# A hybrid decoder step: the order of the input projection's products, transposes and copies

### Which function is being tuned?

```python
for l in range(DEPTH):
    h = rms_norm(x, norm_mix[l])
    # h @ w_in, 3604 columns: fox q,k,v (768) | fox f (4) | dilated q,k,v (768) | delta q,k,v (1536) | b, a (16) | z (512)
    fox_qkv, fox_f, dil_qkv, delta_qkv, delta_b, delta_a, delta_z = jnp.split(h @ w_in, offsets, axis=-1)
    fox_logf = log_sigmoid(fox_f + b_fox_f)
    conv = sum(padded[:, i:i + T] * conv_w[i] for i in range(4))      # over delta_qkv
    q, k, v = split(silu(conv))
    beta, g = sigmoid(b), -exp(a_log) * softplus(a + dt_bias)
    ...   # three kinds of attention, w_out, residual, then the expert retrieval and its residual
```

### Which lines change?

The second part of each layer is untouched. In the projection TensorE's order, with it the order of the weight chunks, of the bank plan, of ScalarE's copies, of VectorE's steps and of GpSimd's stores, becomes: first values (`fv`) tile by tile between the norm's transposes; the three convolution groups; the convolution's transposes with other products between them; dilated values (`dv`); the keys' transposes (`ktok`); b and a; z. VectorE applies the norm's gain tile by tile, and computes the gates after the convolution instead of before.

```diff
-        CHUNKS = [(512, 260), (3076, 528), (0, 512), (772, 512), (1284, 256), (1540, 512), (2052, 512), (2564, 512)]
-        LASTUSE = [("fv", 2), ("z", 2), ("pT", 3), ("pT", 7), ("dv", 2), ("pT", 11), ("pT", 15), ("pT", 19)]
+        CHUNKS = [(512, 260), (1540, 512), (2052, 512), (2564, 512), (0, 512), (772, 512), (1284, 256), (3076, 528)]
+        LASTUSE = [("fv", 2), ("pT", 11), ("pT", 15), ("pT", 19), ("pT", 3), ("pT", 7), ("dv", 2), ("z", 2)]
...
     TensorE, project
-                for t in range(3):
+                for t in range(2):
                     norm_transposes(l, "xT_mix", 0, xn[:, t % 2, :], t)
+                w_wait(pe, l, 0)
+                bk.wait_out(pe, l, "xT_mix", 1)
+                token_rows(l, "fv", 0, 0, 0, 260)
+                norm_transposes(l, "xT_mix", 0, xn[:, 0, :], 2)
+                bk.wait_out(pe, l, "xT_mix", 3)
+                token_rows(l, "fv", 1, 0, 0, 260)
                 crow_loaded.wait(pe, l, 1)
                 transposes(l, "csT", 0, 0, [crow[0:24, c * P:(c + 1) * P] for c in range(12)])
                 bk.wait_out(pe, l, "xT_mix", 5)
-                w_wait(pe, l, 0)
-                for t in range(3):
-                    token_rows(l, "fv", t, 0, 0, 260)
-                w_wait(pe, l, 1)
+                token_rows(l, "fv", 2, 0, 0, 260)
+                feature_rows(l, 1, 8)
+                feature_rows(l, 2, 12)
+                feature_rows(l, 3, 16)
+                conv_rows(l, 0)
+                feature_rows(l, 4, 0)
+                conv_rows(l, 1)
+                for i in range(3):
+                    for c in range(4 * i, 4 * i + 4):
+                        bk.wait_out(pe, l, "pT", 8 + c)
+                    transposes(l, "craw", i, 0, [cT[:, c, SEQ:SEQ + 59] for c in range(4 * i, 4 * i + 4)])
+                feature_rows(l, 5, 4)
+                conv_rows(l, 2)
+                w_wait(pe, l, 6)
                 for t in range(3):
-                    token_rows(l, "ba", t, 1, 0, 16)
-                    token_rows(l, "z", t, 1, 16, 512)
-                feature_rows(l, 2, 0)
-                feature_rows(l, 3, 4)
-
+                    token_rows(l, "dv", t, 6, 0, 256)
                 for t, (n0, r) in enumerate(TILES):
...
                     transposes(l, "ktok", t, 0, [...])
-                w_wait(pe, l, 4)
+                w_wait(pe, l, 7)
                 for t in range(3):
-                    token_rows(l, "dv", t, 4, 0, 256)
-                feature_rows(l, 5, 8)
-                feature_rows(l, 6, 12)
-                conv_rows(l, 0)
-                feature_rows(l, 7, 16)
-                conv_rows(l, 1)
-                for i in range(3):
...
-                    transposes(l, "craw", i, 0, [cT[:, c, SEQ:SEQ + 59] for c in range(4 * i, 4 * i + 4)])
-                conv_rows(l, 2)
+                    token_rows(l, "ba", t, 7, 0, 16)
+                for t in range(3):
+                    token_rows(l, "z", t, 7, 16, 512)
...
     ScalarE, project: the order of its copies after the change (qk_in, conv_out, first_values are the old loops as functions)
+                first_values(0)
+                first_values(1)
...
+                first_values(2)
                 conv_in(8)
                 conv_in(12)
                 conv_silu(0)
...
                 conv_in(16)
+                conv_out(0)
                 conv_silu(1)
...
+                qk_in(0)
+                conv_out(1)
                 for i in range(3):
                     out_of(l, "craw", i, 0, crow[0:59, 512 * i:512 * i + 512], bk.ap("craw", i)[0:59, :])
                 conv_silu(2)
+                qk_in(4)
+                conv_out(2)
...
     VectorE, mix_norm
-                for t, (n0, r) in enumerate(TILES):
+                def gained(t):
+                    n0, r = TILES[t]
                     for hf in range(2):
...
                     if t == 1:
                         between()
+                        gained(0)
+                gained(1)
+                gained(2)
```

More of the change, by code:

```diff
@@ L542, in build @@
         bk.plan("vecT", 0)
-        for i in range(6):
+        for i in range(4):
             bk.plan("xT_mix", i)
+        bk.plan("fv", 0)
+        bk.plan("xT_mix", 4)
+        bk.plan("xT_mix", 5)
+        bk.plan("fv", 1)
         bk.plan("csT", 0)
+        bk.plan("fv", 2)
+        for i in range(8, 20):
+            bk.plan("pT", i)
+        for s, i0 in enumerate((0, 4)):
+            for t in range(3):
+                bk.plan("tk", (s, t))
+            if s == 1:
+                for i in range(3):
+                    bk.plan("craw", i)
+            for i in range(i0, i0 + 4):
+                bk.plan("pT", i)
         for t in range(3):
-            bk.plan("fv", t)
+            bk.plan("tk", (2, t))
         for t in range(3):
[L549 to L552, removed]
+            bk.plan("dv", t)
         for t in range(3):
@@ L555, in build @@
         for t in range(3):
-            bk.plan("dv", t)
-        for i in range(8, 16):
-            bk.plan("pT", i)
+            bk.plan("ba", t)
         for t in range(3):
-            bk.plan("tk", (0, t))
-        for i in range(16, 20):
-            bk.plan("pT", i)
-        for t in range(3):
-            bk.plan("tk", (1, t))
-        for i in range(3):
-            bk.plan("craw", i)
-        for t in range(3):
-            bk.plan("tk", (2, t))
+            bk.plan("z", t)
         LEV = ((1, 2, 4, 8, 16, 32), (1, 2, 4, 8, 16, 32), (1, 2))
@@ L869, in _ @@
             for l in range(DEPTH):
[L871 to L876, removed]
+                for i in range(3):
+                    bk.wait_out(pool, l, "craw", i)
+                stored.by(pool.dma_start(row0(l, outs["conv_state_prompt"]).rearrange("o b i c -> (o b i) c"),
+                                         crow[0:3, :]))
+                for b in range(B):
+                    stored.by(pool.dma_start(row0(l, outs["conv_state_sample"])[:, b].rearrange("o i c -> (o i) c"),
+                                             crow[7 + 7 * b:10 + 7 * b, :]))
                 for t in range(3):
@@ L886, in _ @@
                         stored.by(pool.dma_start(dst[n0:n0 + r, :], kvr[t][0:r, g, :]))
[L888 to L894, removed]
+                gates_ready.wait(pool, l, 1)
+                lo = row0(l, outs["fox_logf_prompt"]).rearrange("o b s h -> (o b s) h")
+                stored.by(pool.dma_start(lo[0:128, :], lgv[:, 0, 0:4]))
+                stored.by(pool.dma_start(lo[128:256, :], lgv[:, 1, 0:4]))
+                stored.by(pool.dma_start(row0(l, outs["fox_logf_sample"]).rearrange("o b s h -> (o b s) h"),
+                                         lgv[0:NS, 2, 0:4]))
                 NP0 = 3 + 6 + 9
@@ L991, in project @@
                     transposes(l, "ktok", t, 0, [qkTp[:, i, n0:n0 + r] if t < 2 else qkTs[:, i, :] for i in (2, 3, 6, 7)])
-                w_wait(pe, l, 4)
+                w_wait(pe, l, 7)
                 for t in range(3):
-                    token_rows(l, "dv", t, 4, 0, 256)
-                feature_rows(l, 5, 8)
-                feature_rows(l, 6, 12)
-                conv_rows(l, 0)
-                feature_rows(l, 7, 16)
-                conv_rows(l, 1)
-                for i in range(3):
-                    for c in range(4 * i, 4 * i + 4):
-                        bk.wait_out(pe, l, "pT", 8 + c)
-                    transposes(l, "craw", i, 0, [cT[:, c, SEQ:SEQ + 59] for c in range(4 * i, 4 * i + 4)])
-                conv_rows(l, 2)
+                    token_rows(l, "ba", t, 7, 0, 16)
+                for t in range(3):
+                    token_rows(l, "z", t, 7, 16, 512)
             def conv_rows(l, s):
@@ L1533, in project, with first_values @@
                     roots(l, t, t, r)
+                def first_values(t):
+                    r = TILES[t][1]
+                    bk.wait_full(act, l, "fv", t)
+                    act.activation(kvr[t][0:r, 0, 256:512], bk.ap("fv", t)[0:r, 0:256], ACT.Copy)
+                    act.activation(fraw[0:r, 4 * t:4 * t + 4], bk.ap("fv", t)[0:r, 256:260], ACT.Copy)\
+                        .then_inc(bk.out_sem("fv", t), 1)
+                first_values(0)
+                first_values(1)
                 bk.wait_full(act, l, "csT")
@@ L1581, in conv_silu, with qk_in, conv_out @@
                     silu_done.by(last)
+                def qk_in(i0):
+                    for i in range(i0, i0 + 4):
+                        bk.wait_full(act, l, "pT", i)
+                        scale = 0.125 if i % 4 < 2 else 1.0
+                        act.activation(qkTp[:, i, :], bk.ap("pT", i)[:, 0:SEQ], ACT.Copy, scale=scale)
+                        act.activation(qkTs[:, i, :], bk.ap("pT", i)[:, SEQ:N], ACT.Copy, scale=scale)\
+                            .then_inc(bk.out_sem("pT", i), 1)
+                def conv_out(s):
+                    for t, (n0, r) in enumerate(TILES):
```

(63 more changed lines are left out.)

### What did one profiled run look like?

How to read it: one execution, slowest core, us unless ns; L and a number is a source line. 1 busy time by engine, 2 the same in 40 slices (tenths; PEclk the granted TensorE clock), 3 DMA queues, 4 the chain that set the end, 5 groups by cost and what they waited for, 6 DMA issues and landing times. The chain is left out here.

```text
span 2544.0 us, 29749 instructions
## 1 busy us (share of the span) xinstructions
PE 2202.0 (87%) x10408; PEld 1187.2 (47%) x10408; DVE 1372.4 (54%) x3285; ACT 557.9 (22%) x1422; POOL 1335.0 (52%) x1204
## 2 busy tenths in 40 slices
PE   8979788989998999977799787889898989999775
PEld 4757465434433434621267574744344344355211
DVE  2146366766654755564512554667566556465555
ACT  1143213122222311221112431121222122112121
POOL 0000036867776776677500000457677677776774
PEclk9979799989999998899999898989899999998988
DMA  5310448999999999999833104689999999999997
GB/s 177 118 69 3 156 150 270 332 360 412 410 412 378 413 409 401 377 418 420 349 105 114 69 3 161 204 255 356 369 412 414 410 384 414 410 408 343 399 418 280
DMA packets 305213, 760.71 MB, mean 299 GB/s; under 512 B 43988, under 2 KB 130244, under 8 KB 304810
## 3 DMA queue, kind: packets, MB, share of 16 engines
q0 software_dynamic: 168016, 608.46, 61.2%
q1 hardware_dynamic: 137050, 150.34, 17.3%
HBM read 751.67 MB, written 6.24 MB: 298 GB/s over the span
## 5 line engine op out<-in xcount | busy, mean ns | idle before, releaser
L929 PE MATMUL psum<-arena 128*128 128x512 f32 (+11 forms) x4980 | 1457.4, 448 | 194.0 <-ACT arena L1799 72.1
L929 PEld LDWEIGHTS psum<-arena 128*128 128x128 f32 (+7 forms) x4980 | 588.9, 158 | 983.4 <-issue 753.9
L2422 DVE CUSTOM_DVE_ANT_0 arena<-arena,side 128x1024 f32<-128x1024 f32 x576 | 701.1, 1220 | 457.2 <-DMA arena<-in_peer_u,side 456.9
L845 POOL DMA_INDIRECT arena<-in_peer_u,side x576 | 687.2, 1193 | 320.9 <-issue 169.5
L857 POOL DMA_INDIRECT arena<-in_peer_v,side x576 | 621.4, 1079 | 323.4 <-PE psum L929 175.7
L929 PE MATMUL psum<-hT,arena 128*128 128x288 f32 (+3 forms) x1728 | 339.5, 359 | 6.7 <-DMA arena<-in_peer_wq 3.7
L929 PEld LDWEIGHTS psum<-hT,arena 128*128 128x128 f32 x1728 | 290.0, 199 | 63.9 <-issue 8.9
L1524 ACT ACTIVATE arena<-psum 128x512 f32<-128x512 f32 (+6 forms) x254 | 123.1, 493 | 794.9 <-PE psum L929 432.0
L1799 ACT ACTIVATE arena<-keep,arena 128x128 f32<-128x128 f32 (+1 forms) x560 | 184.6, 382 | 308.5 <-DVE arena L1839 165.7
L929 PE MATMUL psum<-arena,hT 128*128 128x512 f32 (+8 forms) x640 | 210.4, 458 | 0.9 <-DVE hT L1831 0.9
L929 PEld LDWEIGHTS psum<-arena,hT 128*128 128x128 f32 (+1 forms) x640 | 98.3, 183 | 52.2 <-issue 40.1
(11 more groups left out here) (182 smaller groups left out, 1182.8 us busy)
## 6 DMA issues: line engine op xcount, KB each, us to landing
arena<-in_cache_fox_kv SPq DMA_DIRECT2D x256, 128.0 KB, 7.1
arena<-in_w_in SPq DMA_DIRECT2D x10, 2048.0 KB, 8.6
arena<-in_peer_wq SPq DMA_DIRECT2D x8, 2048.0 KB, 15.5
arena<-in_cache_dil_kv SPq DMA_DIRECT2D x32, 512.0 KB, 11.7
arena<-in_peer_wq SPq DMA_DIRECT2D x16, 1024.0 KB, 17.7
arena<-in_peer_u,side POOLq DMA_INDIRECT x576, 7.9
arena<-in_peer_v,side POOLq DMA_INDIRECT x576, 7.8
arena<-in_w_out SPq DMA_DIRECT2D x4, 2048.0 KB, 9.9
```

Of the source, the lines that this page charges most:

```text
L845: pool.indirect_dma_start(ubuf[i % NU], None, a["peer_u"].rearrange("l e d -> (l e) d"), expert_rows(l, n, k)).then_inc(u_loaded[i % NU], 16)
L929: return pe.matmul(out, lhsT, rhs, start=start, stop=stop)
L2422: v.tensor_tensor_reduce(ubuf[i % NU], ubuf[i % NU], hrow[:, t, :], 1.0, 0.0, ALU.mult, ALU.add, dots[:, i:i + 1]).then_inc(dot_done, 1)
```

### What were the times without the change?

| | before |
|---|---|
| time, median of 3 runs | 2549.92 us (2546.59 to 2557.37) |
| profiled execution, own time | 2545.75 us |
| its span in the trace | 2544.0 us |
| PE (TensorE matmul) busy | 2202.0 us, 87% |
| DVE busy | 1372.4 us, 54% |
| ACT busy | 557.9 us, 22% |
| POOL busy | 1335.0 us, 52% |
| mean granted TensorE clock | 0.929 |

### Did it help?

The edit saved 1.2% of the run time.

| | before | after |
|---|---|---|
| time, median (lowest to highest) | 2549.27 us (2546.59 to 2557.37), 4 runs | 2523.43 us (2522.24 to 2527.62), 4 runs |
| ratio to before, 95% interval | | 0.988 (0.9851 to 0.991) |
| profiled execution, own time | 2545.75 us | 2527.62 us |
| its span in the trace | 2544.0 us | 2525.7 us |
| PE busy | 2202.0 us | 2203.5 us |

The kernel is 25.8 us faster by the medians, 23 to 38 us by the interval of the ratio. TensorE's busy time over the whole kernel is the same, but not in the projections: there it fell from 145.6 and 145.5 us to 141.4 and 140.7 us, because fewer matmuls ran at a lower clock, while the later stages, whose code did not change, were 10.5 us busier in this trace. The greater part of what the projections lost is waiting: TensorE's idle time in them fell by 10.8 and 13.3 us.

A forecast was written before the change was run, and what follows sets the result against it. TensorE was taken to bound the projection, every gap paid in full before the barrier. Saving 15.2 us plus 0.76 us, 16 us a layer and 32 in all, with nothing from the start, gave 2549.9 - 32 = 2518 us, range 2508 to 2533.

The forecast's parts named there:

- The direction: Whole kernel: faster by over 0.5% given 0.91, within 0.5% 0.07, slower 0.02.
- the place: Projection stage, where TensorE sets the time and every gap is paid in full: 16 us a layer saved.
- the main mechanism: Projection: each conv transpose one group (15.7 us) later hides VectorE's and ScalarE's work; part of 15.2 us saved.
- The size by the stage: Projection's last 38.1 us, 16.4 of them waits and lower clock: 15.2 us saved plus 0.76, 16 us a layer.
- The start brings nothing in sum: Projection's start: 1.3 us lost in layer 0 waiting for weights, about 1.3 us saved in layer 1.
- Only z's copy and the barrier remain: Projection's end: z's matmuls last, stores and gates done before they end; an estimated 1.2 us remains.
- Weights come in time: Projection's weight loads: last chunk has over 30 us from its buffer's release, against 17.5 us for the slowest landing.
- The strongest way to slower: Projection's denser stretch granted clock 0.85: 150 us of products lengthen 26 us a layer, 2571 us; slower given 0.02.

### Why was the prediction right, and in which parts wrong?

The forecast was 2518 us, range 2508 to 2533; the kernel went from 2549.3 to 2523.4 us, a ratio of 0.988 (0.9851 to 0.991). The direction, the place and the main mechanism were right. Some terms of the sum were not, and that it came out so close is in part luck, as said below.

**The main cause is the delay of the convolution's transposes.** Before, TensorE stood still for 3.42, 1.98 and 2.87 us in a layer until ScalarE had applied silu to a convolved group, and the matmuls after each stop ran at a lower clock. In the first two waits VectorE's convolution had been done for some 8 and 14 us: ScalarE came late to the silu because in its program it stands behind the copies of the next group's products. Only the third wait contained a convolution. The first two groups' transposes now come one group of products (15.7 us) later, the third's two groups later, and these waits are gone. With the delay alone put into the kernel before, the projection shortened from 164 to 150 us in each layer, 28.6 us in all. With the delay alone taken out of the changed kernel, the waits came back (8.3 us in layer 0, 10.0 in layer 1), the projections grew by 11.8 and 13.7 us, and the time could not be told from that of the kernel before (ratio 0.9997, 0.9971 to 1.0022), though its projections were still 3.2 and 4.5 us shorter. Whether an earlier silu on ScalarE would remove the first two waits without touching TensorE's order was not tested.

**The size by the stage was close.** The prediction took the 38.1 us from the end of the last groups' products to the mixers, subtracted 21.7 us of real work, and so counted the slow matmuls with the waits. It expected 16 us a layer; the traces show 15.0 and 18.2. That is in part luck: two terms that the sum had at nothing partly cancel. The new start brought 0.9 and 3.9 us, and three thin products in a row cost 3.2 and 4.0. Counting waits alone (8.3 us, 3.1 at the barrier and 0.8 before the keys' transposes) would have given 12.2. When the delay was taken out again, in layer 0 the transposes behind the first wait ran at a granted clock of 0.50, and a group of products of 15.69 us took 17.12. The Trainium skill ("TensorE: Matmul & The Clock Gate", "What's actually happening") says that the throttled clock is the default and activity releases it; the traces agree in that the clock fell to its lower level, 1.2 GHz of 2.4, after TensorE had stood and rose again under dense products. It does not fall each time: in layer 1 of that kernel, behind the same wait of 3.42 us, the clock stayed at 1.00 and the group took 15.69 us. What a stop costs beyond itself can therefore be read from these traces only pass by pass.

**"The start brings nothing in sum" was wrong.** The prediction set 1.3 us lost in layer 0, where TensorE would wait for the first weights, against 1.3 us gained in layer 1. The wait came (2.38 us), but layer 0 lost nothing: with the start alone put back as before, layer 0's projection was 0.9 us longer, which is hardly more than traces of unchanged code differ by, and layer 1's 3.9 us. In layer 1, 1.24 us of that are the gaps around the third tile's norm. The rest is matmuls at the lower clock: with the old start the three first-value products took 13.5 us behind small transposes that took 2.3 (granted clock 0.50 in these, 0.60 in the 6.6 us after), with the new start products and transposes together took 13.3 (0.79 in the first 4.6 us, 1.00 in the rest). The prediction counted the small matmuls as mere work to be shifted; started earlier, the dense products had brought the clock up before the small ones came.

**"Only z's copy and the barrier remain" was right for the wait, and missed what z would pay.** The estimate was 1.2 us, measured 0.71. But z's products moved behind three products of 16 columns in a row. TensorE shows busy through these 4.8 us, yet the granted clock in them was 0.84, in the first z product 0.73, and that product took 9.8 us where the next took 6.9. Before, each thin product stood between two wide ones and all z products took 7 us. The wait at the barrier is 4.4 us shorter in the changed kernel with the old start (z last) than in the kernel before with the delay alone (z early), yet their projections are equally long (149.9 and 149.5 us against 149.6 and 149.7): nothing of it was left. With b and a put beside the dilated values the clock stayed at 1.00, the first z product took 7.0 us, and the projections became 3.2 and 4.0 us shorter still; with b and a put in a row in the kernel before, its first z product grew from 7.0 to 8.9 us.

**"Weights come in time" was right.** TensorE waited for weights once, at the start of layer 0.

**The strongest way to slower did not happen as named.** A granted clock of 0.85 over the whole dense stretch would have cost 26 us a layer. The clock was 1.00 from 31.7 to 126.6 us. It did fall in the last part, behind the thin products, and that cost 3 to 4 us a layer.

**From the stage to the kernel something stays open.** The projections are 33.2 us shorter in the traces, the medians differ by 25.8 us; the interval of the ratio, 23 to 38 us, holds both. In the one profiled pair mixers and retrieval were 14.7 us longer after. Over the traces of all seven kernels, none of which changes the code of these stages, mixers plus retrieval of one layer took 1091 to 1106 us, and the kernel with the longest projections (167.6 and 164.7 us) had 1101 and 1103. So no link of these stages with the change is shown, and none is excluded at the size of a few us.

### What carries over to other kernels?

When TensorE sets the time and other engines must work on its result, put enough independent products between the product and its use, and count the other engines' own order into it. VectorE's 7 us and ScalarE's 3 us fit into one group of 15.7 us, and still one group was not enough for the first two groups here, for ScalarE copied that whole group out before it turned to the silu; with two groups in between no wait was left. The delay was worth more than the waits themselves, for the clock stayed up. Price a wait of TensorE by the length of the stretch that it spoils, minus the work at full clock, not by the idle column alone, and expect this price to vary. Do not collect thin products in a row: spread them between wide ones (here worth 3.2 and 4.0 us a layer), and look at the first wide product after them.

### What did the runs show of the hardware?

- A TensorE that the profile shows as fully busy can still lose its clock: in 4.8 us of products of 16 columns, without a gap, the granted clock was 0.84, and 0.73 in the 9.7 us after. The Trainium skill ("TensorE: Matmul & The Clock Gate", "What's actually happening") ties the clock to how busy the engine has been; here the busy share was 100% when it fell, so the busy column of a profile does not foretell it. With the same products spread out the clock was 1.00.
- A stop of TensorE can cost more than its own length: behind a wait of 3.42 us the granted clock was 0.50 in the 2.7 us of transposes that followed. Behind a wait of the same length one layer later it was 1.00.
- The thin products do not act the same in each pass: with the delay taken back, the first z product behind the same thin row took 7.1 us in layer 0 (copies at 146.06 and 153.12 us) and 9.6 us in layer 1 (1405.22 and 1414.78). Over all traces it was slow in 7 of 8 passes behind such a row, and in none of 6 without it.
- The time of a later stage with unchanged code differs by more than some changes are worth: mixers 116.3 to 122.0 us, retrieval 974.2 to 984.7 us over seven traces. Stage lengths in the trace resolved 3 us that the ratio of whole runs did not.
